# Eight column blocks per chunk of h in the head of a hybrid decoder layer, and another order of the modulation and gate loads

### What is the reference?

```
mod = c @ w_ada + b_ada;  shift, scale, gate = split(mod, 3)      # c: 9 rows, w_ada: 4096 x 12288
h = rmsnorm(x) * (1 + scale) + shift
proj = h @ w_in                                                    # w_in: 4096 x 10240
  A: a_b * conv3(a_c * a_x) * silu(a_g)                            # 4 x 1024 columns
  B: RG-LRU(conv4(b_x)) * silu(b_g)                                # 2 x 2048 columns
  C: S5(c_u), gelu, GLU with w_glu (1024 x 1024), * silu(c_g)      # 2 x 1024 columns
x = x + gate * (concat(A, B, C) @ w_out)                           # w_out: 4096 x 4096
y = rmsnorm(x) * g_final
```

### Which lines change?

- `HGROUPS` is 8: a stage has 16 slabs, and all four b_x blocks are made in the head. The group b_x[3] behind the gate columns goes, with its PSUM copies, and `part_b` has four blocks. `BX` is eight buffers of two tiles, two of them in space that the S5 state and other small data had; so the S5 state is loaded later, on GpSimd's queue behind the stores. Each buffer is stored to `part_b` by itself, eight stores in all.
- One pair follows each main slab from the 14th on; the first 16 pairs are spread over the first 13 slabs. No pair runs ahead of slab 0.
- SyncE loads all of the first 32 modulation slabs before the first four weight slabs. ScalarE and VectorE convert slab 0 first, then make h, then convert slabs 1 and 2.
- The S5 steps stand three slabs later in each stage, and the S5 loads one to three slabs later.
- In the projection weight loads run four slabs further ahead in SyncE's queue: loop L361 ends four slabs later, and each gate load follows a weight load for eight slabs ahead. The bursts of a pair's first group move: none at its last slab, one at the second group's slab 0, and the second group's bursts at even slabs. The wait for `gmod_done` stands ahead of a pair's first burst, behind its third slab.

```diff
-HGROUPS, HSTEPS = 7, 8
+HGROUPS, HSTEPS = 8, 8
-SLAB_O = SLAB_B + 5 * SPG
+SLAB_O = SLAB_B + 4 * SPG
-        BX = [at(f"b_x{i}", s + 2048 + BLK * XW * i, BLK, XW) for i in range(3)]
+        BX = [at(f"b_x{i}_{n}", off, 2, XW) for i in range(4) for n, off in enumerate(
+            (s + 2048 + BLK * XW * i, s + 2048 + BLK * XW * i + 2 * XW) if i < 3 else (o_s5h0, s + 6176))]
...
-        pairs_after = {n: [q for q in range(128) if q * HSL // 16 - 3 == n] for n in range(-3, N_H)}
+        pairs_after = {n: [q for q in range(128) if (q - 3 if q >= 16 else q * 13 // 16) == n] for n in range(N_H)}
...
-            for n in range(24):
+            for n in range(KT):
                 ada_in(n)
             for n in range(RING):
                 w_in(n)
-            for n in range(24, KT + RING):
+            for n in range(KT, KT + RING):
                 ada_in(n)
-            s5_batch(0)
-            for n in range(-3, N_H):
-                if n in (HSL - 2, 2 * HSL - 2, 3 * HSL - 2):
-                    s5_batch((n + 2) // HSL)
+            for n in (4, 5):
+                w_in(n)
+            for n in range(N_H):
+                if n == 1 or n in (HSL - 1, 2 * HSL - 1, 3 * HSL - 1):
+                    s5_batch((n + 1) // HSL)
...
-            with sp.Fori(N_H // RING, SLAB_O // RING + 1) as r:
+            with sp.Fori(N_H // RING, SLAB_O // RING + 2) as r:
...
             with sp.Fori(0, 3 * KT // RING - 1) as r:
                 for n in range(RING):
-                    sp.wait_ge(w_lo_done, SLAB_O + r * RING + n + 1)
-                    sp.dma_start(RAW[:, n], a["w"][SLAB_O + (r + 1) * RING + n]).then_inc(w_landed[n], 16)
+                    sp.wait_ge(w_lo_done, SLAB_O + (r + 1) * RING + n + 1)
+                    sp.dma_start(RAW[:, n], a["w"][SLAB_O + (r + 2) * RING + n]).then_inc(w_landed[n], 16)
                     sp.wait_ge(gate_used, r * RING + n + 1)
                     sp.dma_start(ADA2[:, n], a["ada"][first + (r + 1) * RING + n]).then_inc(gate_landed[n], 16)
...
-                pe.wait_ge(gmod_done, p + 1 + 1)
                 for jj in range(2):
                     for c in group_o(2 * p + jj):
-                        if c not in ((1, 3, 5, 7, 9, 11, 13, 15) if jj else (2, 4, 6, 8, 10, 12, 14, 15)):
+                        if c not in ((0, 2, 4, 6, 8, 10, 12, 14, 15) if jj else (2, 4, 6, 8, 10, 12, 14)):
                             continue
+                        if k == 0:
+                            pe.wait_ge(gmod_done, p + 1 + 1)
...
-            for n in range(AHEAD):
-                hi(0, n, first=True)
...
+            act.wait_ge(ada_used, KT)
+            hi(0, 0, first=True)
             h_hi(0)
+            for n in (1, 2):
+                hi(0, n, first=True)
...
-            for g in range(3):
-                wait(hdv_free, N_H - 2 * HSL + 2 * (g + 1))
-                pool.dma_start(part_b[g], BX[g][:]).then_inc(part_out, 16)
-            wait(part_out, 16 * 3)
+            for l in range(8):
+                wait(hdv_free, N_H - 2 * HSL + l + 1)
+                pool.dma_start(part_b[l // 2, :, 2 * (l % 2):2 * (l % 2) + 2], BX[l][:]).then_inc(part_out, 16)
+            wait(part_out, 16 * 8)
+            pool.dma_start(S5H0[:], a["s5h0"]).then_inc(s5h0_in, 16)
...
```

More of the change, by code:

```diff
@@ L56 @@
 Q_B = Q_G + N_G
-Q_O = Q_B + 5
+Q_O = Q_B + 4
 ADA_C = KT
@@ L175, in build @@
         SQA = at("x_sqa", o_h + 8 * T, 4 * T)
-        BX = [at(f"b_x{i}", s + 2048 + BLK * XW * i, BLK, XW) for i in range(3)]
-        RSTD = at("rstd", s + 6176, T)
-        MODT = at("mod_t", s + 6496, 8, 32)
-        SPT = at("softplus_tmp", s + 6752, 4, 16)
+        BX = [at(f"b_x{i}_{n}", off, 2, XW) for i in range(4) for n, off in enumerate(
+            (s + 2048 + BLK * XW * i, s + 2048 + BLK * XW * i + 2 * XW) if i < 3 else (o_s5h0, s + 6176))]
+        MODT = at("mod_t", o_act + NC_ + 2 * SLAB, 8, 32)
+        RSTD = at("rstd", o_b + NC_ + 2 * SLAB, T)
+        SPT = at("softplus_tmp", o_b + NC_ + 2 * SLAB + T, 4, 16)
+        assert 2 * XW <= 512 + 384 and s + 6176 + 2 * XW <= WORDS
         BB = at("s5_bb", s, 8, 2, P)
@@ L242, in build @@
         MS = M[:, :, TP:T].rearrange("p n (s w) -> p n s w", w=DS)
-        part_b = nc.dram_tensor("part_b", (3, P, BLK, XW), F32, kind="Internal").ap()
+        part_b = nc.dram_tensor("part_b", (4, P, BLK, XW), F32, kind="Internal").ap()
         small_in, c_in, s5_in, masks_in = map(sem, ["small_in", "c_in", "s5_in", "masks_in"])
@@ L291, in head_place @@
         def head_place(n):
[L293 to L297, removed]
+            l = n % HSL
+            if l < 8:
+                return BX[l][:, :, 0:TP], BXS[l][:, :, :, 3:]
+            tiles = slice(2 * (l % 4), 2 * (l % 4) + 2)
+            if l < 12:
                 return CST[:, tiles, 0:TP], CSTS[:, tiles, :, 1:]
             return SG[:, tiles, 0:TP], SGS[:, tiles, :, 1:]
-        pairs_after = {n: [q for q in range(128) if q * HSL // 16 - 3 == n] for n in range(-3, N_H)}
+        pairs_after = {n: [q for q in range(128) if (q - 3 if q >= 16 else q * 13 // 16) == n] for n in range(N_H)}
         def ada_place(n):
@@ L373, in _ @@
                 for n in range(RING):
-                    sp.wait_ge(w_lo_done, SLAB_O + r * RING + n + 1)
-                    sp.dma_start(RAW[:, n], a["w"][SLAB_O + (r + 1) * RING + n]).then_inc(w_landed[n], 16)
+                    sp.wait_ge(w_lo_done, SLAB_O + (r + 1) * RING + n + 1)
+                    sp.dma_start(RAW[:, n], a["w"][SLAB_O + (r + 2) * RING + n]).then_inc(w_landed[n], 16)
                     sp.wait_ge(gate_used, r * RING + n + 1)
                     sp.dma_start(ADA2[:, n], a["ada"][first + (r + 1) * RING + n]).then_inc(gate_landed[n], 16)
-            with sp.Fori(3 * KT // RING - 1, N_O * SPG // RING - 1) as r:
+            with sp.Fori(3 * KT // RING - 1, N_O * SPG // RING - 2) as r:
                 for n in range(RING):
-                    sp.wait_ge(w_lo_done, SLAB_O + r * RING + n + 1)
-                    sp.dma_start(RAW[:, n], a["w"][SLAB_O + (r + 1) * RING + n]).then_inc(w_landed[n], 16)
+                    sp.wait_ge(w_lo_done, SLAB_O + (r + 1) * RING + n + 1)
+                    sp.dma_start(RAW[:, n], a["w"][SLAB_O + (r + 2) * RING + n]).then_inc(w_landed[n], 16)
             for n, (g, lo_, hi_) in enumerate(FIN):
@@ L386, in _ @@
             sp.wait_ge(out_y, 16 * len(FIN))
-            sp.wait_ge(part_out, 16 * 3)
+            sp.wait_ge(part_out, 16 * 8)
             sp.wait_ge(out_s, 16 * 8)
@@ L468, in _ @@
                 ada_slab(n, 0)
-            for n in range(-3, 0):
-                pairs(n)
             for n in range(N_H):
@@ L529, in _ @@
                 slab(SLAB_B + 3 * SPG, c, KT, Q_B + 3, H_HI, H_LO, T)
-            for c in range(SPG):
-                slab(SLAB_B + 4 * SPG, c, KT, Q_B + 4, H_HI, H_LO, T)
                 if c in (5, 11):
@@ L594, in _ @@
                 act.dma_start(XH[:, 4 * i:4 * i + 4, :], a["x"][:, 4 * i:4 * i + 4, :]).then_inc(x_in[i], 16)
-            for dst, name in ((PAR, "par"), (S5H0, "s5h0"), (LRU0, "lru"), (CAST, "ca")):
+            for dst, name in ((PAR, "par"), (LRU0, "lru"), (CAST, "ca")):
                 act.dma_start(dst[:], a[name]).then_inc(small_in, 16)
@@ L617, in first_sums @@
                 if n == 0:
-                    act.wait_ge(acc_clear, 5)
+                    act.wait_ge(acc_clear, 10)
                 act.wait_ge(slab_done, n + 1 + 1)
@@ L627, in s5_part @@
                 re, im, dt, mag, sin, cos, fr, fi, ang = (TT[:, n] for n in (0, 1, 2, 6, 7, 8, 12, 13, 5))
-                if l == 0:
+                if l == 3:
                     act.wait_ge(s5_in, 16 * (8 + 5 * i))
@@ L632, in s5_part @@
                     fn(fi, im, ACT.Square).then_inc(s5_act, 1)
-                if l == 2:
+                if l == 5:
                     act.wait_ge(s5_dve, 2 * i + 1)
                     fn(mag, mag, ACT.Exp).then_inc(s5_act, 1)
-                if l == 4:
+                if l == 7:
                     act.wait_ge(s5_dve, 2 * i + 2)
@@ L647, in _ @@
                     first_sums(n - 1)
-                if n == 0:
-                    act.wait_ge(ada_used, KT)
                 hi(0, n + AHEAD, first=n + AHEAD < RING)
-                if l == 11 and st_ < HSTEPS - 1:
+                if l == 13 and st_ < HSTEPS - 1:
                     h_hi(st_ + 1)
@@ L814, in _ @@
                 part_b(i, SLAB_B + i * SPG, Q_B + i, lambda b, n: BROW[:, bass.ds(4 * i + 4 + b, n), :], False)
[L815 to L823, removed]
+            part_b(3, SLAB_B + 3 * SPG, Q_B + 3, lambda b, n: SGB[:, b:b + n, :], True)
             for i in range(4, 8):
@@ L949, in units @@
                     return t[:, w].rearrange("p (u n) -> p u n", n=P)
-                if l == 1:
+                if l == 4:
                     dve.wait_ge(s5_act, 6 * i + 1)
@@ L959, in s5_part @@
                     then(stt(ANG, U1, -PI_1, ANG, MUL, ADD))
-                if l == 3:
```

(42 more changed lines are left out.)

6 lines of the change are left out of this document (2 added, 4 removed).

### What did one profiled run look like?

How to read it: one execution, slowest core, us unless ns; L and a number is a source line. 1 busy time by engine, 2 the same in 40 slices (tenths; PEclk the granted TensorE clock), 3 DMA queues, 4 the chain that set the end, 5 groups by cost and what they waited for, 6 DMA issues and landing times.

```text
span 2117.2 us, 37786 instructions
## 1 busy us (share of the span) xinstructions
PE 1970.1 (93%) x14410; PEld 1755.3 (83%) x14410; DVE 1125.5 (53%) x1507; ACT 808.4 (38%) x1080; POOL 421.2 (20%) x487
## 2 busy tenths in 40 slices
PE   5799999999999999999998899999999898899995
PEld 1477777777779999889998899999988798788995
DVE  2456666445436668757686656554643323323444
ACT  2233322222214443444444446763743323323332
POOL 1000000000003786568765700000000000000000
PEclk9799999999999999999999999999999999999998
DMA  9899999999995443334333444444367767676643
GB/s 389 329 326 339 345 351 338 339 336 347 335 336 205 143 129 112 127 129 130 122 123 123 134 164 159 158 149 160 131 222 247 256 211 250 213 264 240 211 150 124
DMA packets 131716, 470.83 MB, mean 222 GB/s; under 512 B 15328, under 2 KB 18336, under 8 KB 131584
## 3 DMA queue, kind: packets, MB, share of 16 engines
q1 hardware_dynamic: 125712, 448.38, 60.3%
q0 software_dynamic: 4000, 14.34, 1.9%
q10 hardware_dynamic: 1872, 6.33, 0.8%
HBM read 460.98 MB, written 8.02 MB: 222 GB/s over the span
## 4 chain that ended last, share of the span: by engine, by line
PE 69%; DMA 11%; POOL 8%; issue 5%; DVE 5%; ACT 1%; SPq 1%; POOLq 0%; DVEq 0%; ACTq 0%
PE m L411 15%; PE m L413 14%; PE m L412 14%; DMA ada<-in_ada 8%; PE m L455 6%; PE m L457 5%; PE m L456 5%; PE aux L425 5%; DMA w_raw<-in_w 2%; PE aux L556 2%; POOL s_tmpp L1332 1%; POOL s_tmpp L1335 1%; PE aux L519 1%; DVE w_lo L879 1%; POOL sin L1292 1%
## 5 line engine op out<-in xcount | busy, mean ns | idle before, releaser
L879 DVE TENSOR_TENSOR w_lo<-w_raw,w_hi 128x1024 fp32r<-128x1024 f32 x456 | 578.8, 1282 | 640.5 <-ACT w_hi L582 639.2
L411 PE MATMUL m<-h_hi,w_hi 128*128 128x320 f32 x2688 | 850.3, 316 | 40.3 <-DVE mod_gate L1251 17.7
L582 ACT ACTIVATE w_hi<-w_raw 128x1024 fp32r<-128x1024 f32 x456 | 479.1, 1056 | 958.8 <-PE m L413 345.1
L412 PE MATMUL m<-h_lo,w_hi 128*128 128x320 f32 x2688 | 836.7, 311 | 0.0
L413 PE MATMUL m<-h_hi,w_lo 128*128 128x320 f32 x2688 | 836.5, 311 | 0.0
L411 PEld LDWEIGHTS m<-h_hi,w_hi 128*128 128x128 f32 x2688 | 510.7, 190 | 77.9 <-issue 44.7
L412 PEld LDWEIGHTS m<-h_lo,w_hi 128*128 128x128 f32 x2688 | 510.9, 190 | 0.8
L413 PEld LDWEIGHTS m<-h_hi,w_lo 128*128 128x128 f32 x2688 | 510.5, 190 | 0.0
L455 PE MATMUL m<-h_hi,w_hi 128*128 128x320 f32 x896 | 290.5, 324 | 0.0
L457 PE MATMUL m<-h_hi,w_lo 128*128 128x320 f32 x896 | 278.4, 311 | 0.0
L456 PE MATMUL m<-h_lo,w_hi 128*128 128x320 f32 x896 | 278.1, 310 | 0.0
(11 more groups left out here) (250 smaller groups left out, 1630.6 us busy)
## 6 DMA issues: line engine op xcount, KB each, us to landing
w_raw<-in_w SPq DMA_DIRECT2D x456, 512.0 KB, 4.5
ada<-in_ada SPq DMA_DIRECT2D x288, 512.0 KB, 6.2
gate_ring<-in_ada SPq DMA_DIRECT2D x96, 512.0 KB, 5.6
x_head<-in_x ACTq DMA_DIRECT2D x8, 640.0 KB, 13.2
x<-in_x POOLq DMA_DIRECT2D x8, 640.0 KB, 6.0
out_y<-x SPq DMA_DIRECT2D x6, 640.0 KB, 3.4
part_b<-b_x POOLq DMA_DIRECT2D x3, 688.0 KB, 8.1
pad_b<-part_b POOLq DMA_DIRECT2D x3, 688.0 KB, 5.5
```

Source lines behind the costliest of these rows:

```text
L411: mm(out, w_hi, hi[:, k, :], start=k == 0, stop=False)
L412: mm(out, w_hi, lo[:, k, :], start=False, stop=False)
L582: fn(W_HI[:, c % RING], RAW[:, c % RING].rearrange("p (k n) -> p k n", k=2), ACT.Copy).then_inc(w_hi_done, 1)
L879: tt(W_LO[:, c % RING], RAW[:, c % RING].rearrange("p (k n) -> p k n", k=2), W_HI[:, c % RING].bitcast(F32), SUB).then_inc(w_lo_done, 1)
```

### How long did it take before?

| | us |
|---|---|
| median of 3 runs | 2117.64 (2117.43 to 2119.49) |
| the profiled execution | 2118.77 |
| its span, first to last instruction | 2117.2 |
| TensorE busy | 1970.1 (93%) |
| VectorE busy | 1125.5 (53%) |
| ScalarE busy | 808.4 (38%) |
| GpSimd busy | 421.2 (20%) |

### Did it help?

Faster: a run takes 2.7% less time than it did.

The changed kernel takes 2060.89 us (median of 4 runs, 2059.44 to 2061.8) against 2117.93 before: ratio 0.9729, 95% interval 0.9712 to 0.9746, 57 us less. The forecast was 2049.5 (2038 to 2072). The profiled execution took 2060.3 us, its span is 2058.7: the forecast for the span was 2049.1, so 9.6 us are to be explained. They are the difference of two misses of opposite sign: the head gained 5.5 us more than forecast, the output projection 14.7 us less.

The account below looks back on a forecast made before the run. It took transfers to bound the first part and TensorE the rest. Head -21.5, earlier first slab -11.2, projection boundaries -43.2 and projection start +7.8 gave -68.1 us: span 2049.1, median about 2049.5, range 2038 to 2072.

Parts of the forecast that it names:

- The first slab: Head's start: slab 0 starts at 68 us, -16 us; four pairs moved between slabs cost +4.8, net -11.2.
- Sixteen slabs moved at no cost: Branch B to head: +56.3 us in the head and -56.3 behind it, nothing in sum.
- One pair per slab: Head: two doublings per stage go; the loss falls from 34 to 12.5 us, so -21.5 us.
- The projection's start: Output projection's first burst waits for gate loads, +8.2 us, clock 3, `w_lo` waits of 3.4 go: net +7.8.
- the last stage: Head's last stage: eight stores to `part_b` within eight slabs cost 5 us more, between 0 and 7.
- All 32.7 us of waits go: Projection's group boundaries: waits for `out_tmp` and `mod_gate` vanish, with 10.5 us of half clock: together -43 us.
- rivals: Four other outcomes: head loses at every pair (0.09), boundaries stay open (0.11), gate loads late (0.02), weights not early (0.03).
- Rival 2: Projection boundaries do not close because ScalarE's and VectorE's tail holds the next conversions: +21 us, 2071; chance 0.11.

Follow-up runs that it names:

- `gates_first`: The changed kernel with the four first gate loads ahead of the weight load that waits for `w_lo` of the projection's fourth slab: 2049.06 us, ratio 0.9677.
- `doubles`: The changed kernel with two modulation pairs behind one slab once in every eight slabs, same slabs and bytes: 2085.08 us, ratio 0.985 to the kernel before.
- `unroll`: The changed kernel with TensorE's loop over the projection's first three pairs of groups written out: 2044.08 us, ratio 0.9651 to the kernel before.
- `a_pairs`: The changed kernel with two groups (32 slabs) a turn in TensorE's branch A loop, in place of one: 2071.61 us, ratio 0.9788 to the kernel before.

### Why the prediction came out as it did

**Right, by its own steps.** The first slab: forecast 68, measured 68.37, and the step inside too (the 32nd modulation slab used at 62, measured 62.2, where VectorE's transpose starts). This part rests on the trace; it was not run alone. Sixteen slabs moved at no cost: -55.9 behind the head for 56.3. One pair per slab: the waits fell from 26.2 to 3.6 us. The projection's start: forecast +8.2 for the first burst and 3 for the clock, measured 8.3 + 0.4 and half of 6.4 to 6.9 = 3.3. The cause, the place in SyncE's queue, is shown by `gates_first`. The waits for `out_tmp` are gone, and the copies start during the group's last slab, as in rows 10; whether the queue order alone does it, or the bursts' new places too, was not run apart.

**Mis-sized: the last stage.** I took 5 us for the eight stores (0 to 7). They cost nothing: from 611.5 to 651.5 us TensorE was busy for 39.91 of 40.00 us, while the DMA engines moved 395 GB/s at a share of 1.01. (The limit of 358 that the prediction set beside its sum did not bind here.) The 4.0 us wait of rows 8 that I scaled up was, as I read it now, a double pair that met a store: in `doubles` the one double pair that stands behind several stores waits 3.1 us (2.40 at 666.4, then 0.66), against 1.7 lost at the average doubling, and in the changed kernel, with single pairs, no wait stands beside the stores. The loss left in the head is 610.5 - 604.2 = 6.3 us (3.6 of waits, and half of the 5.5 us of work up to 73.9 at clock 0.50), where I had 12.5. That is 6 us more gain than forecast, nearly all of it the 5 us for the stores.

**The step that failed: "All 32.7 us of waits go".** It is the step on the projection's boundaries. I read what ended the two long waits, `mod_gate`, and asked what TensorE would wait for next among the data. I put at nothing what else took place at that moment on TensorE itself. The boundary that I took as the model, 5 to 6, shows no wait because the loop over p ends there and runs straight on; the boundaries 1 to 2 and 3 to 4 are returns of a loop of 32 slabs. Their 5.0 us stood under the 8.9 us of rows 3, and the edit laid them bare. In numbers: -43.2 forecast, 2 x 5.0 back, and half of 3.5 and 5.0 us at the half clock, makes -28.9; with the start's +8.6 (8.7 of waits, 3.3 for the clock, less the 3.4 us of `w_lo` waits) the projection gives -20.3, and -20.7 was measured. Without the 6 us that the head gave beyond its forecast the total would have been as much further off: that it missed by 11 us and not by 17 is luck.

None of the rivals came true, and the case that did was not among them. Rival 2 (the boundaries keep half of their gain, 2071) had the right place, but another reason: no conversion was late.

What the runs show by themselves is this: blocks of 16 KB on q8, silence for a body of 16 slabs, nine to ten loads per turn for 32 slabs, and a stall of 3.2 to 5.8 us at each return of the long body where no wait covers it.

The Trainium skill, "Runtime: NRT & Kernel Launch", section Instruction fetch mechanics, says that an engine's instructions are loaded in blocks of 16 KB and gives TensorE room for 2048 instructions. By the 256 instructions that it gives for a block, 2048 are eight blocks (an estimate from that page): the long body's nine to ten do not fit into them, and four to five for the short one do (my estimate, half of the loads per turn of the long one). The runs agree with that, but no length between was tried. The section says too that crossing into the next block is mostly hidden; this agrees with the head, where 33 blocks went by between 100 and 600 us with 2.0 us of waits, all for modulation weights, and with `unroll`. The same section says that a taken branch to a target outside "the current 2-page window" must wait until the target is fetched. The stall at the long body's return agrees with that. A window of two pages, however, does not fit the short body of four to five blocks, which turns without a load and without a stall.

### What carries over to other kernels?

Before an edit takes a wait away, list what else the waiting engine does at that point, the return of its own loop included: here it cost nothing under a wait of 6 to 9 us and showed up when the wait went. A boundary that is free of waits is a model for another only if the engine's own program is the same there. In this kernel, writing the loop out and taking the first gate loads out from behind the late weight load brought a further 26 us. And where a ring of a few slots feeds an engine, look at the largest burst between two refills before the mean rate: the same bytes cost 24 us more in fourteen double bursts than evenly spread.

### What did the runs show of the hardware that was not expected?

TensorE stands still for 5.0 us when a loop with a body of 32 slabs returns (10 loads of 16 KB on q8 from 1645 to 1783 us, one turn), and not when the body has 16. Written out, the same work has 8 loads there and no stall. The trace may name another releaser for such a stall, as `w_lo` at two of three returns in `a_pairs`. Bodies of lengths between were not tried, so where it begins is open.

The DMA engines moved 395 GB/s over 40 us at a share of 1.01, beside stores from GpSimd's queue, with no wait for TensorE. Over the whole head it was 341 GB/s at 0.94 with 3.6 us of waits for modulation weights after, and 337 GB/s at 0.93 with 26 us before: neither the share nor the rate told which head was waiting.
